# Attention over key blocks: suffix sums carried into the logits, or rounds added under an exponential factor

**Profiler page.** The page is one execution under the profiler, slowest core; times in us unless marked ns, Lnnn a source line. Parts: engine busy times, 40 slices in busy tenths (PEclk is TensorE's granted clock), DMA queues, the critical chain, the costliest instruction groups (busy, mean ns, idle before and its releaser), DMA issues.

```text
span 1661.2 us, 23020 instructions; the slowest of 8 cores (1641.6 to 1661.2 us)
## 1 busy us (share of the span) xinstructions
PE 1352.5 (81%) x6852; PEld 551.0 (33%) x6852; DVE 934.5 (56%) x1505; ACT 701.7 (42%) x852; POOL 652.6 (39%) x516
## 2 busy tenths in 40 slices
PE   3989878776478686889777677989567799999998
PEld 2434323222123132323222223434223344444443
DVE  5765889997379798778745465422112244211123
ACT  3311747764467676777655553211001222111111
POOL 1001878887346687777645502223244000000000
PEclk9989979988789899989988997999788899999999
DMA  9622435445746755556599929548999632444131
GB/s 216 127 79 103 148 122 174 142 159 127 195 114 156 223 186 184 171 186 210 161 157 188 184 70 237 125 101 188 166 164 166 129 127 102 102 77 77 26 102 64
DMA packets 71469, 238.18 MB, mean 143 GB/s; under 512 B 8934, under 2 KB 9190, under 8 KB 66998
## 3 DMA queue, kind: packets, MB, share of 16 engines
q0 software_dynamic: 45648, 145.47, 42.1%
q1 hardware_dynamic: 25702, 91.24, 15.8%
HBM read 280.27 MB, written 34.74 MB: 190 GB/s over the span
## 4 chain that ended last, share of the span: by engine, by line
PE 51%; DMA 15%; DVE 13%; issue 12%; ACT 5%; POOL 2%; SPq 1%; DVEq 0%; another core or an unknown queue 0%; ACTq 0%; POOLq 0%
PE ps L889 17%; PE ps L894 10%; DMA arena<-cache_v,arena 7%; PE ps L867 6%; PE ps L842 4%; DVE arena L1161 4%; DMA arena<-cache_k,arena 4%; DVE arena L1163 2%; PE ps L927 2%; PE ps L962 2%; DMA arena<-x1s 2%; PE ps L870 2%; PE ps L828 2%; DMA arena<-x 1%; PE ps L950 1%
## 5 line engine op out<-in xcount | busy, mean ns | idle before, releaser
L1487 POOL TENSOR_TENSOR arena<-arena 128x1024 f32<-128x1024 f32 x128 | 302.3, 2362 | 131.1 <-DVE arena L1172 69.3
L889 PE MATMUL ps<-arena 128*128 128x512 bf16 (+1 forms) x1760 | 327.9, 344 | 0.0
L867 PE MATMUL ps<-arena 128*128 128x512 bf16 x768 | 208.3, 420 | 39.7 <-DVE arena L1332 17.6
L1030 ACT ACTIVATE arena<-ps,arena 128x1024 f32<-128x1024 f32 (+1 forms) x160 | 163.9, 1025 | 106.8 <-PE ps L927 52.8
L889 PEld LDWEIGHTS ps<-arena 128*128 128x128 bf16 x1760 | 148.3, 99 | 176.5 <-issue 20.1
L1365 DVE TENSOR_TENSOR arena<-ps,arena 128x512 bf16<-128x512 f32 (+1 forms) x110 | 62.5, 584 | 255.1 <-PE ps L889 230.9
L1056 ACT ACTIVATE arena<-ps,arena 128x1024 bf16<-128x1024 f32 (+1 forms) x160 | 164.4, 1028 | 98.1 <-PE ps L963 74.3
L1128 ACT ACTIVATE arena<-ps 128x512 f32<-128x512 f32 (+1 forms) x110 | 56.4, 512 | 347.2 <-PE ps L889 294.5
L1429 POOL DMA_INDIRECT arena<-cache_v,arena x128 | 123.8, 967 | 166.4 <-PE ps L854 123.8
L1179 DVE TENSOR_REDUCE arena<-arena 128x16 f32<-128x1024 f32 x128 | 155.3, 1213 | 32.1 <-POOL arena L1487 32.0
L1042 ACT ACTIVATE arena<-arena 128x1024 bf16<-128x1024 f32 (+1 forms) x160 | 154.5, 966 | 30.0 <-DVE arena L1163 23.0
(11 more groups left out here) (142 smaller groups left out, 1528.4 us busy)
## 6 DMA issues: line engine op xcount, KB each, us to landing
arena<-w_gu POOLq DMA_DIRECT2D x22, 1024.0 KB, 9.0
arena<-wmb SPq DMA_DIRECT2D x24, 768.0 KB
arena<-x SPq DMA_DIRECT2D x32, 512.0 KB, 11.8
arena<-x1s SPq DMA_DIRECT2D x32, 512.0 KB, 5.1
x1s<-arena SPq DMA_DIRECT2D x16, 512.0 KB
y<-arena SPq DMA_DIRECT2D x16, 512.0 KB, 3.0
arena<-w_m POOLq DMA_DIRECT2D x8, 768.0 KB, 13.1
wmb<-arena SPq DMA_DIRECT2D x8, 768.0 KB, 10.8
```

Source lines behind the costliest of these rows:

```text
L867: return pe.matmul(out, w[:, off + n, :], rhs[:, n, :], start=st, stop=sp_)
L889: return pe.matmul(out[:, 0:nn], w[:, 0 if kd == "fg" else 1, n, (f % 2) * 128:(f % 2) * 128 + 128], h2[:, n, c0:c0 + nn], start=st, stop=sp_)
L1030: act.activation(e_t[s % 2][:, :, cols(s):512], pz(s)[:, :, cols(s):512], AF.Exp, bias=sbb[:, h:h + 1]).then_inc(e_made, 1)
L1487: pool.tensor_tensor(k3, k3, qb_t.unsqueeze(1).broadcast_to([128, TK, 512]), ALU.mult).then_inc(k_multiplied, 1)
```

**Starting point.**

| | before |
|---|---|
| time, median of 3 (lowest to highest) | 1666.65 us (1664.59 to 1667.97) |
| profiled execution, span of the slowest core | 1661.2 us |
| PE busy | 1352.5 us (81%) |
| DVE busy | 934.5 us (56%) |
| ACT busy | 701.7 us (42%) |
| POOL busy | 652.6 us (39%) |
| DVE L1172, cast of the running sum | x160, 88.7 us, mean 555 ns |
| DVE L1161, pair sum | x128, 124.7 us, mean 975 ns |
| PE L963, last matmul of `tri` | x160, from 169.5 to 982.9 us |
| mean granted TensorE clock of the core | 0.917 |

**Computes.**

```python
def stick_breaking(q, k, v, bias, q_pos, k_lo):
    z = jnp.einsum('bqhd,bkhd->bhqk', q, k) * (HEAD_DIM ** -0.5) + bias[None, :, None, None]
    mask = (s_idx[None, :] < q_pos[:, None]) & (s_idx[None, :] >= k_lo)
    log_beta = jax.nn.log_sigmoid(z)
    log_1m = jnp.where(mask, jax.nn.log_sigmoid(-z), 0.0)        # -softplus(z)
    suffix = lax.cumsum(log_1m, axis=3, reverse=True) - log_1m   # over all later keys
    w = jnp.where(mask, jnp.exp(log_beta + suffix), 0.0)
    return jnp.einsum('bhqk,bkhd->bqhd', w, v)
```

**Change tried.** The suffix sums of later blocks are no longer added to the logits. Instead the negated softplus of all blocks done so far is summed over keys in PSUM bank 4 (`carry`), ACT takes its exponential (`factor`), and the output of each round, a group of its own in one of the fillers' banks, is multiplied by the factor of the rounds before it and added to the output on DVE (`att_add`). The meta part is scaled in the same way with the last factor (`efin`). DVE's running sum, the `ones` matmuls and the band matmuls of the meta step go. Of a step's filler units a third moves behind the `av` of the step. A filler group that is not drained yet keeps its bank. POOL's product no longer waits for a cast.

```diff
@@ the order
-            emit("sum", s)
             if dec and dec[0][0] == "K":
-                k_slot[dec[0]] = s
                 sample_item(dec.pop(0))
             emit("tri", s)
+            if closes(s):
+                emit("carry", rounds.index(s))
             if s + 1 < NS:
                 emit("exp1", s + 1)
+            if s >= 1 and closes(s - 1):
+                emit("factor", rounds.index(s - 1))
             emit("exp3", s)
-            give(rate(starts[c + 1] - 3 - s), True)
+            units = rate(starts[c + 1] - 3 - s)
+            give(units - units // 3, True)
             if c < 2 and s + 2 == starts[c + 1]:
                 give(10 ** 6, False)
             if s + 2 < NS:
                 emit("z", s + 2)
             if s + 1 < NS:
                 emit("ln", s + 1)
-                emit("ones", s + 1)
             if is_meta(s):
+                if part[0]:
+                    give(DEPTH[fill[0][1]] - part[0], False)
                 for hq in range(4):
                     whole("MV", c, hq)
-            elif steps[s][1] % 2 == 1:
-                emit("av", s)
-                if last(s):
-                    emit("odrain", s)
+            elif closes(s):
+                key = ("AV", rounds.index(s))
+                open_group(key)
+                emit("av", key[1])
+                emit("drain", key)
+            give(units // 3, False)
@@ banks
         def open_group(key):
+            while on_bank[rot[0][rot[1] % len(rot[0])]] in undrained:
+                rot[1] += 1
             b = rot[0][rot[1] % len(rot[0])]
@@ TensorE
-            def att_ones(s):
...
-                    for a in range(2):
-                        pe.matmul(Z[:, a, tu:512], nones_b, sum_tile(s - 2)[:, tu:512], start=False, stop=True,
-                                  skip_group_check=True)
+            def att_carry(k):
+                s = rounds[k]
+                t0 = cols(s)
+                if k == 0:
+                    pe.wait_ge(*drained(*att_before[4]))
+                else:
+                    pe.wait_ge(factor_made, k)
+                for a in range(2):
+                    for r in (s - 1, s):
+                        p0 = head(r)[1]
+                        ins = pe.matmul(CARRY[p0:p0 + 64, t0:512], nones_b[:, 0:64], sp_t[r % 2][:, a, t0:512],
+                                        start=first(s) and a == 0, stop=True, skip_group_check=True)
+                ins.then_inc(carried, 1)
@@ att_av
+                out = bank("AV", k)
                 for a in range(2):
                     for r in (s - 1, s):
                         hr, p0 = steps[r][1], head(r)[1]
-                        ins = pe.matmul(PB[4][p0:p0 + 64, t0:512], v_sb[:, i - a, hr * 64:(hr + 1) * 64],
-                                        w_t[r % 2][:, a, t0:512], start=False, stop=last(s) and a == 1)
-                        if a == 1:
-                            ins.then_inc(av_done, 1)
+                        ins = pe.matmul(out[p0:p0 + 64, t0:512], v_sb[:, i - a, hr * 64:(hr + 1) * 64],
+                                        w_t[r % 2][:, a, t0:512], start=a == 0, stop=a == 1)
+                ins.then_inc(av_done, 1)
@@ ScalarE
@@ att_ln
-                    if not is_meta(s - 2):
-                        act.wait_ge(S_made, number["sum", s - 2])
+                    if rounds_before(s) > 0:
+                        act.wait_ge(carried, rounds_before(s))
+            def att_factor(k):
+                c, h, i = steps[rounds[k]]
+                act.wait_ge(carried, k + 1)
+                if last(rounds[k]):
+                    if c >= 1:
+                        act.wait_ge(*drained("MV", c - 1, h // 2))
+                elif k >= 2:
+                    act.wait_ge(*drained("AV", k - 1))
+                t0 = cols(rounds[k])
+                act.activation(factor_tile(k)[:, t0:512], CARRY[:, t0:512], AF.Exp).then_inc(factor_made, 1)
@@ VectorE
-            def att_sum(s):
...
-                    dve.tensor_tensor(pair_t, sp[:, 0, :], sp[:, 1, :], ALU.add).then_inc(pair_made, 1)
...
-                    dve.tensor_tensor(S, S, pair_t, ALU.add).then_inc(S_made, 1)
...
-                dve.tensor_copy(sum_tile(s), S).then_inc(Sb_made, 1)
+            def att_add(key):
+                k = key[1]
+                s = rounds[k]
+                out, up = bank(*key), drain_sem["av_read"]
+                o = oF[:, steps[s][1] // 2, :]
+                dve.wait_ge(av_done, k + 1)
+                if first(s):
+                    dve.tensor_copy(o[:, 256:512], out[:, 256:512]).then_inc(up, 1)
+                    return
...
+                dve.wait_ge(factor_made, k)
...
+                dve.tensor_tensor(av_t[:, t0:512], out[:, t0:512], factor_tile(k - 1)[:, t0:512], ALU.mult).then_inc(up, 1)
+                dve.wait_ge(up, k + 1)
+                dve.tensor_tensor(o[:, t0:512], o[:, t0:512], av_t[:, t0:512], ALU.add).then_inc(oF_made, 1)
@@ the drain of MV
-                    dve.wait_ge(oF_made, 4 * c + hq + 1)
-                    dve.tensor_tensor(oT[c % 3][:, hq, :], out, oF[:, hq, :], ALU.add).then_inc(up, 1)
+                    dve.tensor_tensor(av_t, out, efin[hq], ALU.mult).then_inc(mv_scaled, 1)
+                    dve.wait_ge(mv_scaled, n)
+                    dve.tensor_tensor(oT[c % 3][:, hq, :], av_t, oF[:, hq, :], ALU.add).then_inc(up, 1)
@@ GpSimd
                     pool.wait_ge(k_land[j % 3], 16 * (j // 3 + 1))
-                    if it in k_slot and not is_meta(k_slot[it]):
-                        pool.wait_ge(Sb_made, number["sum", k_slot[it]])
```

More of the change, by code:

```diff
@@ L24 @@
 ARENA_F32 = 53200
-CB = {"ident": (0, 128), "ntri": (128, 128), "dmask2": (256, 256), "ntri16": (512, 128), "band": (640, 240)}
-CB_N = 880
+CB = {"ident": (0, 128), "ntri": (128, 128), "dmask2": (256, 256), "ntri16": (512, 128)}
+CB_N = 640
 CF = {"sum16": (0, 16), "ustr": (16, 128), "sel": (144, 256), "gmix": (400, 8), "gffn": (408, 8),
@@ L134, in build_program @@
         cb = CON.take([128, CB_N], BF16)
-        ident_b, ntri_b, dmask2_b, ntri16_b, band_b = (
-            cb[:, CB[nm][0]:CB[nm][0] + CB[nm][1]] for nm in ("ident", "ntri", "dmask2", "ntri16", "band"))
+        ident_b, ntri_b, dmask2_b, ntri16_b = (
+            cb[:, CB[nm][0]:CB[nm][0] + CB[nm][1]] for nm in ("ident", "ntri", "dmask2", "ntri16"))
         cf = CON.take([128, CF_N])
@@ L198, in build_program @@
         w_t = [ATT.take([128, 2, 512], BF16) for _ in range(2)]
[L199 to L202, removed]
+        ef_t = [ATT.take([128, 512]) for _ in range(2)]
+        efin = [ATT.take([128, 512]) for _ in range(4)]
+        av_t = ATT.take([128, 512])
         hT = [HTR.take([128, 8, 512], BF16) for _ in range(4)]
@@ L263, in last, with closes, rounds_before @@
             return steps[s][2] == 1
+        def closes(s):
+            return not is_meta(s) and steps[s][1] % 2 == 1
+        rounds = [s for s in range(NS) if closes(s)]
+        def rounds_before(s):
+            return sum(r < s - (not is_meta(s) and closes(s)) for r in rounds)
         DEPTH = {"turn": 8, "turn2": 8, "k": 8, "v": 8, "q": 8, "kt": 4, "cg": 8, "xc": 8, "bg": 8, "qb": 1, "us": 1,
@@ L273, in build_program @@
         rot = [list(range(8)), 0]
+        undrained = set()
         def emit(*item):
             order.append(item)
+            if item[0] == "drain":
+                undrained.discard(item[1])
         def open_group(key):
+            while on_bank[rot[0][rot[1] % len(rot[0])]] in undrained:
+                rot[1] += 1
             b = rot[0][rot[1] % len(rot[0])]
             rot[1] += 1
+            undrained.add(key)
             bank_of[key] = b
@@ L439, in sample_item @@
                 emit(*it)
-        k_slot = {}
         starts = [min(s for s in range(NS) if steps[s][0] == c) for c in range(4)] + [NS]
@@ L580, in build_program @@
                 emit("xr", 1, tl + 3)
-        DRAIN = {"turn": "h_made", "turn2": "h_made", "k": "k_staged", "v": "v_staged", "q": "q_in", "kt": "kt_in",
+        DRAIN = {"AV": "av_read", "turn": "h_made", "turn2": "h_made", "k": "k_staged", "v": "v_staged", "q": "q_in", "kt": "kt_in",
                  "cg": "cg_in", "xc": "u_made", "bg": "yc_made", "qb": "qb_made", "us": "us_in", "V": "v_added",
@@ L604, in build_program @@
                 count("norm", it)
-            elif it[0] == "sum" and not is_meta(it[1]):
-                count("sum", it[1])
-            elif it[0] in ("kcast", "vcast", "madd", "sig", "xm", "hload", "odrain"):
+            elif it[0] in ("kcast", "vcast", "madd", "sig", "xm", "hload"):
                 count(it[0], it[1:])
@@ L651, in build_program @@
             sem("oF_made"))
-        pair_made, S_made, Sb_made = sem("pair_made"), sem("S_made"), sem("Sb_made")
+        carried, factor_made, mv_scaled = sem("carried"), sem("factor_made"), sem("mv_scaled")
         idx_made, k_multiplied, k_reduced = sem("idx_made"), sem("k_multiplied"), sem("k_reduced")
@@ L724, in cols @@
```

(79 more changed lines are left out.)

**Effect.** The kernel now needs 2.4% more time.

| | before | after |
|---|---|---|
| time, median | 1665.85 us | 1709.66 us |
| ratio, 95% interval | | 1.0241 [1.0198, 1.0283] |
| profiled execution, span of the slowest core | 1661.2 us | 1709.8 us |
| first step to last meta step, mean of eight cores | 819.4 us | 851.2 us |

One of the four runs of the changed kernel took 1800.70 us with the four cores of one die at a granted clock of 0.81, not 0.90, and the ratio leaves it out; the median does not.

The account below looks back on a forecast made before the run. No single engine was taken to bound the attention loop; a ring of Ln, triangle and Exp, with PE's queue between, ends each step. Sum: 1667 - 66 (steps) - 8 (meta steps) + 10 (landings) = 1603 us, range 1565 to 1650.

Parts of the forecast that it names:

- 0.7 us that leave the place ahead of the scores: Attention loop, each step: a third of the filler matmuls moves from ahead of the scores, covering ACT's 0.63 us wait.
- 0.4 us a step, 66 us in all: Attention loop: each of 164 steps of 5.0 us shortens by 0.4 us, 66 us together.
- the needs of the two engines: Attention loop, after the change: ACT needs 3.5 us a step, PE some 3.9, of 5.0 us today.
- The forecast of 8 us from the band matmuls: Four meta steps: 14 us of band matmuls go from PE; the meta steps give about 8 us more gain.
- The 10 us given back for landings: Attention loop: landings of gathered keys and values get less cover in shorter steps, so 10 us is lost again.
- PE loses 35 us: Tensor engine in the loop: 71 and 14 us of matmuls removed, 50 us of half-width matmuls added.
- The rival, ScalarE as the ring's true limit at 1690 us: Attention loop: ACT's added 50 us come on the path in full, time about 1690 us; chance of slower 0.10.
- The other half of that rival, the filler banks: Same rival: value groups in the fillers' three banks, drained behind DVE's waits for the factor, stop the fillers.
- 195 forecast: DVE busy time: about 300 us of sums and cast removed, about 105 us added, so 195 us less.
- 50 forecast: ACT busy time: one exponential of 512 columns a round, 0.69 us each, about 50 us more.
- the ring of Ln, triangle and weights' Exp: Attention loop: chain Ln, triangle, Exp, with the PE queue between, said to end each step; DVE was to leave it.

**Why the prediction was wrong.**

The prediction was 1603 us; the kernel took 1709.66 us, a ratio of 1.0241 [1.0198, 1.0283]. Two steps failed: one brought the loss, the other took away the gain.

**The main cause of the loss is the order of the work, not the arithmetic.** The moved third of the fillers was priced as matmuls only, as 0.7 us that leave the place ahead of the scores. But the code that hands them out there also pops the gaps of the list, and so it takes ScalarE's sigmoids with it. All twelve sigmoids of the loop moved forward, from behind the Exp that makes a step's weights to ahead of it. One costs ScalarE 4.5 us, 1.28 for a table load, 1.91 for itself and 1.28 for the load back, and in the new place the whole of it stands ahead of the next weights' Exp, for which the scores of the step after next wait. Four orders of the changed kernel, as ratios to the kernel before with 95% intervals, show it:

| | no filler late | a third late |
|---|---|---|
| sigmoids in their old place | 1.0029 [1.0010, 1.0048] | 1.0009 [0.9998, 1.0020] |
| sigmoids late | 1.0074 [1.0046, 1.0103] | 1.0241 [1.0198, 1.0283], the change |

The late sigmoids alone cost 0.45%, by intervals that just touch, the late fillers alone nothing, and with the late fillers the sigmoids' place is worth 2.3% (1668.4 against 1709.7 us). The traces put the loss beside the sigmoids: the 60 steps around the twelve took 394.5 us in the changed kernel and 362.4 us with the sigmoids put back (means of eight cores), the other steps of the loop 456.7 and 454.7. The same order put on the kernel before, with its arithmetic left as it was, took 1728.1 us, a ratio of 1.0368 [1.0345, 1.0391]. In the trace TensorE's wait at the scores for the weights' Exp was 20.6 us before, 75.4 in the changed kernel, 21.3 with the third late and the sigmoids in place, 15.7 with neither late, and 56.9 with the sigmoids late and no filler late. Why the two add up to more than their sum is read from the timelines and not isolated: with the sigmoid late, TensorE's only work in its 4.5 us are the fillers ahead of the scores, seven where there were ten (1.67 us against 2.32), and the third given away delays the triangle, for which ScalarE waited 133.5 us in the changed kernel and 77.0 with the sigmoids late alone. By itself that wait costs nothing: it was 129.9 us with the sigmoids put back. The sigmoids also waited longer themselves when late, 39 us in all against 26 in their old place, but 36 with no filler late (means of eight cores). The kernel with the sigmoids put back also stops its late stretch at a gap, which was not tried by itself.

On ScalarE's table load the Trainium skill ("ScalarE: Activation LUTs", What ACT_TABLE_LOAD costs) states 1283 ns for the load, and 2.66 us for a switch with a drain. The trace agrees on the load, 1283 ns in each of 15; in the timeline the load began 0.02 us after the Exp before it had ended and the sigmoid 0.01 us after the load, so here a switch costs 1.28 us.

**The step "0.4 us a step, 66 us in all" failed.** The 0.4 us were not worked out from the needs of the two engines given beside them (3.5 and 3.9 of 5.0 us), and they were put on all 164 steps. With the sigmoids put back, the changed kernel took 1.0009 [0.9998, 1.002] of the time before, and in the old order of all items 1.0029, so the new arithmetic gave nothing there. Some steady steps did become faster. The medians of a pair of steps, over eight cores, from before to the kernel with the sigmoids put back, are 7.98 to 7.02 us in the second chunk (steps 18 to 48) and 8.2 to 7.0 in the later part of the third (steps 74 to 97), where 0.8 were forecast for each pair. In the fourth chunk no gain shows: steps 100 to 136 took 174.3 and 175.4 us. And the whole loop went from 819.4 to 817.1 us only. By stage it reads as follows:

- Steps 18 to 48, the second chunk: 125.1 to 115.2 us, the one large gain; steps 72 to 136 went from 306.3 to 301.3 us. The first chunk, steps 0 to 15, had none (56.6 and 56.3).
- The three meta steps inside the loop with the steps beside them: 65.1 to 65.5 us. The forecast of 8 us from the band matmuls failed: in their place stand four products and four sums on VectorE, and TensorE waited up to 5.67 us in a row for them. In the loop that is 14.8 us of waiting with the sigmoids put back. Before, the value matmuls of the meta steps waited 2.3 us and the band matmuls 14.3 us for the cast, so the one wait took the place of the other (means of eight cores).
- Steps 64 to 72, with the softmax part of the sample rows: 39.7 to 45.0 us. Steps 136 to 163, with the gathered values: 167.9 to 175.3 us. What lengthened these two was not tried; TensorE's wait for VectorE's sums of the sample rows is in the first of them before as well (5.7 us in both kernels on core 5); in the second, at step 161, one of 4.8 us is new.

The 10 us given back for landings were not seen either: TensorE's waits in the loop for landings of cached values went from 14.0 to 9.2 us. These rows of the changed kernel, core 1, are the meta step's wait:

```profile
373.86 0.68 DVE L1354 TENSOR_TENSOR arena<-ps,arena 128x512 f32<-128x512 f32 x1
374.63 2.08 DVE L1356 TENSOR_TENSOR arena<-arena 128x512 bf16<-128x512 f32 x1
...
376.96 0.59 PE L880 MATMUL ps<-arena 128*128 128x512 bf16 x1 [5.67 <-DVE arena L1356]
```

**The step "PE loses 35 us" had its terms right and did not come out.** The removed matmuls took 72.0 and 13.5 us in the kernel before and the added ones 50.4 us in the changed one, 35 us less. But in the loop TensorE was busy for 633.1 us before, 629.8 after and 621.3 with the sigmoids put back (means of eight cores). The matmuls that stayed took longer, the triangle's 155.7 us before and 165.6 after. A part of this is TensorE's clock. The mean granted clock fell from 0.916 and 0.917 on the two dies to between 0.885 and 0.906 on the cores of the changed kernel. After each of the 124 waits of TensorE over 4.5 us in the changed kernel's loop, all cores counted, the granted clock of the next 3 us was 0.51 in the mean, which is near its lower level, 1.2 GHz of 2.4. There were 54 such waits before, 44 with the sigmoids put back, 78 with the sigmoids late alone and 131 in the old arithmetic under the new order, so this count goes with the loss. These windows of core 1 show one case, TensorE's busy time first, the granted clock third from the end:

```profile
676.00:680.30 4.30, 0.00 (x0) 0.00 (x0) 1.83 (x3) 4.27 (x6) 4.11 (x4) 1.00 0.93 305
680.40:684.00 3.60, 3.60 (x10) 0.87 (x12) 1.52 (x2) 1.89 (x2) 3.06 (x2) 0.53 0.46 146
686.00:690.00 4.00, 4.00 (x20) 1.44 (x19) 2.50 (x3) 3.00 (x5) 3.73 (x3) 1.00 0.89 311
```

After 4.95 us of idle time the clock is 0.53, and ten matmuls fill 3.6 us, where twenty fill 4.0 us at the full clock. So removed matmuls that turn into long waits give back less than they cost.

**The rival, ScalarE as the ring's true limit at 1690 us, was nearer by its time and wrong by its cause.** The factor's exponentials cut to 64 columns took 26 us from ScalarE, and the ratio was 1.0023, no better than the 1.0009 with all of them; the pair of steps stayed at 7.02 us. By the timeline it is the string on TensorE behind the weights' Exp, scores, value matmuls, late fillers and triangle, that sets the steady step; no run tried this. The other half of that rival, the filler banks, shows as TensorE's wait for VectorE's copies out of them, 17.6 us before and 27.1 after. It was 28.5 us with the sigmoids put back, where nothing was lost, so it is not the loss.

**What held.** VectorE's busy time fell by 184 us (195 forecast), in part by luck. The working put the removed sums at about 300 us, though 1.34 us for each of 128 pair sums makes 348 with the rest; that was the pair sum's mean in one stretch, over the kernel it was 0.98, and all that went took 339 us. The added product, sum and copies took 125 us and not 105, as the sum's mean was 1.12 us, and the products of the meta steps came on top. ScalarE's rose by 33 us (50 forecast; the exponential took 0.59 us of 512 columns and 0.38 of 256, not 0.69). VectorE did leave the ring of Ln, triangle and weights' Exp: Ln waited 29.8 us for its sums before and TensorE 24.1 us for its cast, and both waits are gone. But the loop did not become shorter by them. VectorE, though busy for 148.3 of the 160 us from 240 to 400 us, ended few steps, and the wait of the weights' Exp for the triangle grew from 94 to 124 us with the sigmoids put back (means of eight cores).

**Left open.** Holding GpSimd's product back until VectorE's sum of the round was done took the changed kernel from 1709.7 to 1695.4 us, a ratio of 1.0175 [1.0155, 1.0196] to the kernel before, not 1.0241, while that sum fell only from 1.12 to 1.02 us in the mean. The product's pace matters by some 11 to 14 us, by a way that is not settled, and half of what the profiled executions show of it lies behind the loop. The 5 us behind the loop are not explained either; with the product held back they were 1 us.

**What to carry to other kernels.**

When fillers are handed out from a list, moving some of them moves everything that stands between them: look up where each item that is not a matmul lands, above all a function that needs another table, since its 4.5 us come on the path of whatever ScalarE does next. Before pricing removed work, find what ends the wait at each step: 184 us less on an engine that was 93% busy in one stretch bought nothing here. And change the order and the arithmetic apart: here the new arithmetic gave nothing in the old order (1.0029) and 1.2% in the new one, and the new order cost more than that.

**What the runs showed of the hardware.**

A VectorE sum of two SBUF tiles that starts while GpSimd's product runs ends only after it: on the eight cores of the changed kernel all 150 such sums of 512 columns did, by at least 0.55 us, with a median length of 2.01 us, and 142 with nothing running on GpSimd took 0.69. Core 1 of the changed kernel, GpSimd's product and the sum, and then core 5, with no product running:

```profile
687.55 2.35 POOL L1507 TENSOR_TENSOR arena<-arena 128x1024 f32<-128x1024 f32 x1
...
688.38 2.08 DVE L1192 TENSOR_TENSOR arena<-arena 128x512 f32<-128x512 f32 x1
```

```profile
709.14 0.69 DVE L1192 TENSOR_TENSOR arena<-arena 128x512 f32<-128x512 f32 x1
```

The product ended at 689.90 us and the sum at 690.46; alone it takes 0.69 us. The multiplication just ahead of it, which reads one of its inputs from PSUM, took 0.69 us beside the same product, and so did all 144 that started in one. The Trainium skill ("SBUF — State Buffer", SBUF: two separate sides) says that an operation of VectorE with two SBUF inputs and one of GpSimd that reads SBUF take a port pair in turn, each for its whole length. The trace agrees, with 0.56 us from the product's end to the sum's.
